# A recurrent state walk on TensorE: fixed PSUM banks, the carried state added by one wide product, and a new order of the products in each step

**Profile.** How to read it: one execution, slowest core, us unless ns; L and a number is a source line. 1 busy time by engine, 2 the same in 40 slices (tenths; PEclk the granted TensorE clock), 3 DMA queues, 4 the chain that set the end, 5 groups by cost and what they waited for, 6 DMA issues and landing times.

```text
span 2404.0 us, 40144 instructions
## 1 busy us (share of the span) xinstructions
PE 2280.8 (95%) x17202; PEld 1700.4 (71%) x17202; DVE 1744.5 (73%) x2951; ACT 636.9 (26%) x1318; POOL 236.2 (10%) x261
## 2 busy tenths in 40 slices
PE   7999989999997999999999999899998998999998
PEld 3586558888884688888755665766756754768975
DVE  3786477887799888878946869797797425767553
ACT  1314341111002311111033344544444412111111
POOL 2000000201541002024500000000000000000000
PEclk9999999999998999999999999999999999999999
DMA  8232335544532233343313000010010031221102
GB/s 341 74 119 97 140 114 174 172 165 163 177 130 80 79 130 122 135 149 127 118 64 120 23 36 21 23 36 22 21 34 6 20 121 70 88 70 53 36 18 105
DMA packets 43905, 227.95 MB, mean 95 GB/s; under 512 B 4752, under 2 KB 6928, under 8 KB 27600
## 3 DMA queue, kind: packets, MB, share of 16 engines
q1 hardware_dynamic: 23136, 140.56, 16.2%
q0 software_dynamic: 20016, 82.72, 10.1%
q10 hardware_dynamic: 576, 2.11, 0.3%
HBM read 219.07 MB, written 6.29 MB: 94 GB/s over the span
## 4 chain that ended last, share of the span: by engine, by line
PE 83%; DVE 12%; ACT 2%; issue 2%; DMA 1%; POOL 0%; ACTq 0%; DVEq 0%; POOLq 0%
PE ps L692 21%; PE ps L2349 10%; PE ps L914 7%; PE ps L3412 6%; PE ps L2127 3%; PE ps L1048 3%; PE ps L464 2%; PE ps L1747 2%; PE ps L2359 2%; PE ps L2368 2%; PE ps L3666 2%; PE ps L3863 2%; PE ps L3520 2%; PE ps L1249 1%; PE ps L3073 1%
## 5 line engine op out<-in xcount | busy, mean ns | idle before, releaser
L2349 PE MATMUL ps<-H,ring 128*128 128x256 f32 (+1 forms) x832 | 271.4, 487 | 5.4 <-ACT LW L2568 2.6
L692 PE MATMUL ps<-right_sums,left_sums 128*128 128x256 f32 x1056 | 242.8, 379 | 2.7 <-DVE left_sums L672 2.7
L2349 PEld LDWEIGHTS ps<-H,ring 128*128 128x128 f32 x832 | 157.4, 190 | 112.9 <-issue 92.8
L692 PEld LDWEIGHTS ps<-right_sums,left_sums 128*128 128x128 f32 x1056 | 200.5, 190 | 30.6 <-DVE left_sums L672 3.5
L692 PE MATMUL ps<-H,ring 128*128 128x256 f32 x704 | 164.7, 385 | 11.3 <-ACT H L635 11.3
L914 PE MATMUL ps<-G,ring 128*128 128x256 f32 x704 | 159.8, 379 | 0.0
L692 PEld LDWEIGHTS ps<-H,ring 128*128 128x128 f32 x704 | 135.1, 193 | 34.0 <-issue 11.5
L914 PEld LDWEIGHTS ps<-G,ring 128*128 128x128 f32 x704 | 133.8, 190 | 18.2
L384 POOL DMA_DIRECT2D ada_late<-ada_rest x104 | 55.9, 538 | 687.4 <-DVE mod L364 375.0
L759 ACT ACTIVATE C<-U,params_sb 128x512 f32<-128x512 f32 x44 | 35.8, 814 | 315.1 <-DVE U L784 315.1
L692 PE MATMUL ps<-H,left_sums 128*128 128x256 f32 x352 | 87.3, 389 | 0.0
(11 more groups left out here) (655 smaller groups left out, 4969.3 us busy)
## 6 DMA issues: line engine op xcount, KB each, us to landing
ada_late<-ada_rest POOLq DMA_DIRECT2D x104, 512.0 KB, 3.8
ring<-w_up SPq DMA_DIRECT2D x44, 1024.0 KB, 4.8
ring<-w_down SPq DMA_DIRECT2D x16, 1024.0 KB, 4.9
ring<-ev_in SPq DMA_DIRECT2D x15, 1024.0 KB, 4.8
ring<-od_in SPq DMA_DIRECT2D x15, 1024.0 KB, 4.9
ada_early<-ada_rest POOLq DMA_DIRECT2D x24, 512.0 KB, 4.9
ada_first_sb<-ada_first SPq DMA_DIRECT2D x7, 1024.0 KB, 16.4
ring<-ab_in SPq DMA_DIRECT2D x7, 1024.0 KB, 6.2
```

Source lines behind the costliest of these rows:

```text
L692: return pe.matmul(product(k, n, j), lhsT[:, i, :], rhs[:, i, :], start=(i == 0), stop=(i == 3))
L2349: mm = pe.matmul(k.ps[:, bank + b, 0:tn], wv[:, kk, (i % 2) * P:(i % 2 + 1) * P], k.H[:, kk, t0:t0 + tn], start=(kk == 0), stop=(kk == DT ...
```

**Timings so far.**

- median of 3 runs: 2403.95 us (2402.38 to 2406.59)
- span of the profiled execution: 2404.0 us
- PE busy: 2280.8 us, 95% of the span
- DVE busy: 1744.5 us, 73%
- ACT busy: 636.9 us, 26%
- one walk, from its first PB copy to its last: 24.02 to 25.16 us, six of them

**Computes.**

```python
def rwkv7_scan(r, w, k, v, kk, bb, s0, reverse):
    def step(s, inp):
        r_t, w_t, k_t, v_t, kk_t, b_t = inp
        sa = jnp.einsum('bhij,bhj->bhi', s, kk_t)
        s = s * w_t[:, :, None, :] - sa[..., None] * b_t[:, :, None, :] + v_t[..., None] * k_t[:, :, None, :]
        return s, jnp.einsum('bhij,bhj->bhi', s, r_t)
```

**Change tried.**

`chain_bank` loses its alternation: rhs and solved always lie in bank 2d, the state sum in bank 2d+1. The carried state is added by one product of 128 x 128 weights (`ident`) for both heads in place of two of 64 x 64, and it now opens the state sum (`start=True`) instead of standing in its middle; it moves from behind the solved products to before them, right behind the rhs products. The state values then add to it and wait for it. The out product of direction 0 moves from before the solved products to behind them; the rhs values stand directly behind each direction's state product; the out values of direction 0 for a chunk move into the next step.

```diff
 def chain_bank(d, c, what):
-    x = c % 2
-    return 2 * d + {"rhs": x, "solved": 1 - x, "state": x}[what]
+    return 2 * d + {"rhs": 0, "solved": 0, "state": 1}[what]
...
 def state_values_pe(k, p, d, c):
+    if c:
+        k.nc.tensor.wait_ge(*k.when("state kept", p, d, c))
     for h in range(2):
         mm = k.nc.tensor.matmul(...,
-                                start=True, stop=False)
+                                start=(c == 0), stop=False)
...
 def state_kept_pe(k, p, d, c):
-    k.nc.tensor.wait_ge(*k.when("state values", p, d, c))
-    for h in range(2):
-        k.nc.tensor.matmul(k.ps[half(h), chain_bank(d, c, "state"), CK:2 * CK], k.r("ident64")[half(h), :], k.SC[half(h), NK * d + c - 1, 2, :],
-                           start=False, stop=False)
+    k.nc.tensor.matmul(k.ps[:, chain_bank(d, c, "state"), CK:2 * CK], k.c("ident"), k.SC[:, NK * d + c - 1, 2, :], start=True, stop=False)\
+        .then_inc(*k.says(PE, "state kept", p, d, c))
...
 (walk_pe, behind the rhs products)
-        if c == 1:
-            pe.wait_ge(*(k.when("mixed", "r", p + 1) if p + 1 < RT else k.when("early out kept", 0)))
-            out_values_pe(k, p, 0, 0)
-        elif c:
-            out_values_pe(k, p, 1, c - 1)
-            out_pe(k, p, 0, c - 1)
+            if c == 1:
+                pe.wait_ge(*(k.when("mixed", "r", p + 1) if p + 1 < RT else k.when("early out kept", 0)))
+            out_values_pe(k, p, 0, c - 1)
+            if c + 1 < NK:
+                for d in range(2):
+                    state_kept_pe(k, p, d, c)
+            if c > 1:
+                out_values_pe(k, p, 1, c - 1)
...
 (behind the solved products and state values)
-        if 0 < c < NK - 1:
-            for d in range(2):
-                state_kept_pe(k, p, d, c)
+        if c:
+            out_pe(k, p, 0, c - 1)
         if c == 1:
-            out_pe(k, p, 0, 0)
             if p + 1 < RT:
                 pe.wait_ge(*k.when("mixed", "v", p + 1))
             out_values_pe(k, p, 1, 0)
         if c + 1 < NK:
             for d in range(2):
-                if c == 0:
-                    pe.wait_ge(*k.when("state values", p, d, c))
+                pe.wait_ge(*k.when("state values", p, d, c))
                 pe.wait_ge(*k.when("solved kept", p, d, c))
...
                 mm.then_inc(*k.says(PE, "state mm", p, d, c + 1))
-            rhs_values_pe(k, p, 0, c + 1)
+                rhs_values_pe(k, p, d, c + 1)
         if c:
             out_pe(k, p, 1, c - 1)
-        if c + 1 < NK:
-            rhs_values_pe(k, p, 1, c + 1)
-        if c:
-            out_values_pe(k, p, 0, c)
-    out_values_pe(k, p, 1, NK - 1)
+    for d in range(2):
+        out_values_pe(k, p, d, NK - 1)
```

**Outcome.** Run time went up by 1.1%.

The changed kernel took 2427.1 us in the median of 4 runs (2423.14 to 2447.8), the kernel before 2405.27 us in the median of 4 in the same comparison. The ratio is 1.0111, with a 95% interval from 1.0086 to 1.0137: slower. Between the medians it is 21.8 us; the interval of the ratio stands for 20.7 to 33.0 us.

The account below looks back on a forecast made before the run. The six walks' chain of ACT and PE steps was taken to bound the kernel, PE's other products mattering only beyond ACT's gaps. 4.0 us a walk, 24.1 for six, on 2404.0 gave 2428 us, range 2411 to 2435.

Parts of the forecast that it names:

- The mechanism that it named as likeliest: Wide loads at 0.11 us a pass plus array-shape switches delay solved by 0.36 us in steps 1 to 10; chance 0.62.
- The wide product in the first slot: Between rhs and solved products, four wide passes and two switches: solved at 0.99 instead of 0.63 us, +0.36 a step.
- PB to SC: ACT's interval from PB copy to SC copy: 1.00 instead of 0.64 us in steps 1 to 10.
- SC to state: ACT's interval from SC copy to state multiply: 0.73 us every step, +0.03 in steps 2 to 10, -0.09 in step 1.
- State to PB: ACT's interval from state multiply to the next PB copy: unchanged at 0.83 us, holding no free choice.
- The new waits and the banks: State values' and state product's added waits, and products' changed banks within a step: no cost.
- The end of a walk: Behind the last solved product, out 0 now stands ahead of the last out products: eight more matmuls, +0.23 us.
- The sum: Over a whole walk, 10 x 0.36 + 9 x 0.03 - 0.09 + 0.23 = 4.0 us; six walks 24.1 us.
- Rival 1: First slot: switch or load pace fails to show, +0.14 to +0.17 a step, 12 us in all, 2416; chance 0.14.
- Rival 2: Wide product fits hidden in the first slot, -0.5 us a walk, -3 in all, 2401; chance 0.12.
- Rival 3: Switch breaks side-by-side running and waits behind it: +0.45 a step, 4.9 a walk, 29 in all, 2433; chance 0.12.

Follow-up runs that it names:

- experiment 3: Changed kernel with each wide 128 x 128 kept product issued twice in a row, the second overwriting the first with the same numbers; 2460.59 us, ratio 1.0254.
- experiment 4: Changed kernel with each wide product split into two, all 128 rows and 64 columns of the identity for each half of the result; 2416.71 us, ratio 1.0056.
- experiment 1: Changed kernel with the kept product again two 64 x 64 products, left at its new early place opening the sum; 2409.42 us, ratio 1.0026.
- experiment 2: Kernel before with only the kept product made one 128 x 128 product a direction, at its old place behind the state values; 2426.03 us, ratio 1.008.
- experiment 5: Changed kernel with the out values of direction 1 moved from behind the wide products to behind the out product of direction 0; 2434.26 us, ratio 1.0114.
- experiment 6: Kernel before with one more wait: PE waits for its own rhs product before ACT's PB copy, direction 0, steps 1 to 11; 2409.47 us, ratio 1.0013.
- experiment 8: experiment 7's kernel with the wait for direction 1's rhs values moved from before the rhs product to before the out values; 2396.65 us, ratio 0.9972.
- experiment 7: Kernel before with fixed banks, narrow kept products at their old place and state values moved before the solved product; 2404.53 us, ratio 0.9994.

**Why the prediction was right, point by point.**

The forecast was 2428 us, slower by 24.1; measured were 2427.1 and 21.8 us between the medians, and 17.8 in the profiled execution. The mechanism that it named as likeliest is the one that happened. That the total came within a microsecond is in part luck, as the sum below shows.

- *The wide product in the first slot.* Forecast +0.36 a step, solved at 0.99 from the first rhs matmul; measured 1.00, so the PE side was right: 0.10 us to get in, 0.11 a pass. To get out it took 0.15 from the last stream's end instead of 0.10, but the last of the four passes began 0.04 earlier than worked out, and the two cancel. Experiments 3 and 4 show the pace and the switch apart, and 1 and 2 that the shape costs this wherever it stands. PB to SC was nevertheless 1.05, not 1.00: the out values of direction 1 now stand between the wide product and solved, and ACT's copy starts 0.43 instead of 0.38 after solved (1518.56 to 1518.99). Without the out values there (step 1, experiment 5) it is 0.99. That the out values are the cause is shown; how they hold ACT's copy back stays open.
- *SC to state.* 0.73, as read from step 0. The prediction took two waits in a row as the reason without having measured one; experiment 6 shows that price (0.08).
- *State to PB.* Unchanged at 0.83, as forecast, but wrongly called free of any choice: experiment 8 takes 0.08 of it away. That error was outside the sum, since both kernels have it.
- *The new waits and the banks.* Free, as forecast: experiment 1 has both and its PB to SC is 0.64.
- *The end of a walk.* +0.23 forecast, 0.25 measured.
- *The sum.* Forecast 4.0 a walk, the intervals give 4.37 (4.12 and 0.25), 26.2 for six in place of 24.1. What was not foreseen is that everything else in the profiled execution took 8.4 us less than in that of before, 6.3 of them by fewer stalls of PE. I had called these movable by 1.5 us. This and the too small +0.36 have opposite signs and cancel in part, which is luck; the interval of the ratio (20.7 to 33.0 us) holds both sums.

The Trainium skill's rule, TensorEngine Tiling, Key Properties (changing the tiling mode drains TensorE), agrees with this case: 0.10 us of standstill ahead of the wide product and 0.15 behind it, once and not for each product of a series (experiment 3). The Trainium skill, TensorE: Matmul & The Clock Gate, LDWEIGHTS, gives P / 1.2 ns for P columns; the 0.11 us from load to load at 128 columns agrees, though a load's own record lasts 0.19. For 64 columns experiment 4 can't tell, because there load and stream take the same 0.055.

Rival 1, half the price, fails by the same rows: the switch and the pace of 0.11 both show. Rival 2, the wide product hidden, fails by the first slot: from the last out values' start to solved it took 0.75 us, not the 0.40 that there were. Rival 3, more than priced, is nearer in its size (+0.45 forecast, 0.41 measured, 4.9 and 4.37 a walk) than in its reason: out values and solved do start side by side behind the wide product (1518.55 and 1518.56), and what exceeds 0.36 comes behind the start of solved.

**What to carry to other kernels.**

Before two half-size products are joined into a full one, look at what stands around it: among 64 x 64 products the full shape pays for a change on both sides, and its passes run at the pace of the load when the load is wider than the stream. Ask of each slot between two copies how much of it is filled; here 0.12 us were free and 0.75 were needed where 0.40 were. And in a chain of short hops, count the waits before each hop: one that is already satisfied still costs if it stands right before the one that counts, and here it cost nothing once it stood in front of filler for which PE had time.

**What the runs showed of the hardware that had not been expected.**

- A second wait directly in front of the decisive one costs PE about 0.08 us (0.73 against 0.64, and 0.83 against 0.75), even when it is already satisfied. Moving such a wait forward (experiment 8), with the state values ahead of solved (experiment 7), took 1.35 us off the shortest walk.
- PE's granted clock fell to 0.50 in some walks. With the narrow product (experiment 1, walk of pair 4) it was 0.50 in the walk's first 5.27 us, 0.96 in the next 6 and 1.00 after that. With the 128 x 128 product it stayed at 0.50 for 23 and 19 us of two walks in experiment 2 and for 37.7 us in experiment 5, with PE busy 97 to 98% of the time. But all six profiled walks of the changed kernel had 1.00, with the same product, and so had five of the six in experiment 3 (the sixth 0.98); what decides it stays open. The wide versions also scatter more (the changed kernel 2423 to 2448 us with mean clocks of 0.989 to 0.971, the kernel before 2397 to 2410).
- PE's stalls for instructions that wait for nothing move by several microseconds from one order of instructions to another (9.2 to 3.3 us in the three groups of the scores, which nobody had changed). Differences below 0.3% between such versions can't be put down to the chain alone; experiment 7 gained 0.67 us in the shortest walk, and its gain shows in the totals only when runs with like granted clocks are compared.
